# Attention groups of two heads: scores, maxima and exponentials counted per head instead of per pair

## The diff under test

Each of the three semaphores for scores, maxima and exponentials now counts units, two to a group. `shape` and `probs` wait for and signal each unit by itself, and the scores of a group in `scores` wait for the bank of each unit by itself. For the two branches with split operands, the order of the six score products of a group changes from alternating between the heads (product 1 of head 0, product 1 of head 1, product 2 of head 0, ...) to the three products of head 0 and then those of head 1. In the second block's memory attention the scores and the DVE's wait stay by group. Waits elsewhere are only counted anew.

```diff
@@ -1182,7 +1182,7 @@
                         nc.gpsimd.tensor_scalar(p_, p_, g["st"][:, 3, 1:2], g["gates"][1], ALU.mult, ALU.mult).then_inc(att_weight_p, 1)
 
             attention("nsa")
-            pool.wait_ge(att_max, att_stage["nsa"][1])
+            pool.wait_ge(att_max, 2 * att_stage["nsa"][1])
             link(ms(keep[:], 1.0))
             link(ms(keep[:, 0:S:CH], 0.0))
             link(nc.gpsimd.tensor_scalar(centre, eye2[:], -1.0 / HD, None, ALU.add))
@@ -1413,14 +1413,14 @@
 
             def scores(g):
                 n = g["n"]
-                if n >= 2:
-                    pe.wait_ge(att_exp, n - 1)
-                last = scored([(g["s"][w][:, 0:g["N"]], u["q"], u["k"]) for w, u in enumerate(g["units"])])
-                last.then_inc(att_scores, 1)
+                for w, u in enumerate(g["units"]):
+                    if n >= 2:
+                        pe.wait_ge(att_exp, 2 * (n - 2) + w + 1)
+                    scored([(g["s"][w][:, 0:g["N"]], u["q"], u["k"])]).then_inc(att_scores, 1)
 
             def begun(job, name, np_, outs):
                 t, sums_, _, v = job
-                pe.wait_ge(att_exp, max(g["n"] for g in groups[0:att_stage[name][1]] if g["n"] % 2 == t.bank // 2) + 1)
+                pe.wait_ge(att_exp, max(g["n"] for g in groups[0:att_stage[name][1]] if g["n"] % 2 == t.bank // 2) * 2 + 2)
                 pe.wait_ge(att_out, outs)
                 opened(t)
                 for i, p in enumerate(sums_[0][1][0:np_]):
@@ -1641,8 +1641,8 @@
                 n = g["n"]
                 if g is mem1[0]:
                     pe.wait_ge(evac_v, max(x[0].order for x in rw_jobs if x[4] is None) + 1)
-                pe.wait_ge(att_exp, n)
-                scored([(g["s"][w], u["q"], u["k"]) for w, u in enumerate(g["units"])]).then_inc(att_scores, 1)
+                pe.wait_ge(att_exp, 2 * n)
+                scored([(g["s"][w], u["q"], u["k"]) for w, u in enumerate(g["units"])]).then_inc(att_scores, 2)
 
             def mem_turn(g):
                 n = g["n"]
@@ -2102,11 +2102,10 @@
                 n = g["n"]
                 if n >= 4:
                     act.wait_ge(att_turned, n - 3)
-                act.wait_ge(att_max, n + 1)
                 for w in range(2):
-                    last = A(g["P"][w][:, 0:g["N"]], g["s"][w][:, 0:g["N"]], ACT.Exp, scale=-1.0,
-                             bias=g["st"][:, 0, w:w + 1], accum_out=g["st"][:, 2, w:w + 1])
-                last.then_inc(att_exp, 1)
+                    act.wait_ge(att_max, 2 * n + w + 1)
+                    A(g["P"][w][:, 0:g["N"]], g["s"][w][:, 0:g["N"]], ACT.Exp, scale=-1.0,
+                      bias=g["st"][:, 0, w:w + 1], accum_out=g["st"][:, 2, w:w + 1]).then_inc(att_exp, 1)
 
             def attention(name, at=0):
                 g0, g1 = att_stage[name]
@@ -2359,11 +2358,10 @@
                 n = g["n"]
                 if n - mem1[0]["n"] >= 3:
                     act.wait_ge(att_turned, n - 2)
-                act.wait_ge(att_max, n + 1)
                 for w in range(2):
-                    last = A(g["P"][w], g["s"][w], ACT.Exp, scale=-1.0,
-                             bias=g["st"][:, 0, w:w + 1], accum_out=g["st"][:, 2, w:w + 1])
-                last.then_inc(att_exp, 1)
+                    act.wait_ge(att_max, 2 * n + w + 1)
+                    A(g["P"][w], g["s"][w], ACT.Exp, scale=-1.0,
+                      bias=g["st"][:, 0, w:w + 1], accum_out=g["st"][:, 2, w:w + 1]).then_inc(att_exp, 1)
 
             def rp_squares(j):
                 act.wait_ge(mixed, shift_n[6 + j] + 1)
@@ -2745,11 +2743,10 @@
             def shape(g):
                 n = g["n"]
                 N = g["N"]
-                dve.wait_ge(att_scores, n + 1)
                 for w, u in enumerate(g["units"]):
-                    last = V.tensor_tensor_reduce(g["s"][w][:, 0:N], g["s"][w][:, 0:N], u["D"], -u["slope"], 3.0e38,
-                                                  ALU.add, ALU.min, g["st"][:, 0, w:w + 1])
-                last.then_inc(att_max, 1)
+                    dve.wait_ge(att_scores, 2 * n + w + 1)
+                    V.tensor_tensor_reduce(g["s"][w][:, 0:N], g["s"][w][:, 0:N], u["D"], -u["slope"], 3.0e38,
+                                           ALU.add, ALU.min, g["st"][:, 0, w:w + 1]).then_inc(att_max, 1)
 
             def attention(name, at=0):
                 g0, g1 = att_stage[name]
@@ -2757,7 +2754,7 @@
                 def weigh(g):
 
                     st = g["st"]
-                    dve.wait_ge(att_exp, g["n"] + 1)
+                    dve.wait_ge(att_exp, 2 * g["n"] + 2)
                     if g["n"] >= 3:
                         dve.wait_ge(att_weight_p, g["n"] - 2)
                     V.reciprocal(st[:, 3, :], st[:, 2, :]).then_inc(att_share, 1)
@@ -3084,15 +3081,14 @@
                                        ALU.mult, ALU.add).then_inc(mixed, 1)
 
             def mem_shape(g):
-                dve.wait_ge(att_scores, g["n"] + 1)
+                dve.wait_ge(att_scores, 2 * g["n"] + 2)
                 for w in range(2):
-                    last = V.tensor_tensor_reduce(g["s"][w], g["s"][w], zeros[:, :], -1.0, 3.0e38,
-                                                  ALU.add, ALU.min, g["st"][:, 0, w:w + 1])
-                last.then_inc(att_max, 1)
+                    V.tensor_tensor_reduce(g["s"][w], g["s"][w], zeros[:, :], -1.0, 3.0e38,
+                                           ALU.add, ALU.min, g["st"][:, 0, w:w + 1]).then_inc(att_max, 1)
 
             def mem_weigh(g):
                 st = g["st"]
-                dve.wait_ge(att_exp, g["n"] + 1)
+                dve.wait_ge(att_exp, 2 * g["n"] + 2)
                 dve.wait_ge(att_weight_p, g["n"] - 2)
                 V.reciprocal(st[:, 3, :], st[:, 2, :]).then_inc(att_share, 1)
                 dve.wait_ge(att_share, g["n"] + 1)
```

## The computation

```python
s_s = einsum('bqgrd,bgqkd->bgrqk', qc, kg) * scale - slopes * dist_s
p_s = softmax(where(mask_s, s_s, -1e30)) * mask_s
o_s = einsum('bgrqk,bgqkd->bqgrd', p_s, vg)
...
s_w = einsum('bqgrd,bkgd->bgrqk', qc, kwc) * scale - slopes * dist_w
p_w = softmax(where(mask_w, s_w, -1e30)) * mask_w
o_w = einsum('bgrqk,bkgd->bqgrd', p_w, vwc)
o = g[0] * o_c + g[1] * o_s + g[2] * o_w
...
s = einsum('bshd,bmhd->bhsm', q, k) * HEAD_DIM ** -0.5      # memory attention
o = einsum('bhsm,bmhd->bshd', softmax(s), v)
```

## Where the time went without the edit

| | |
|---|---|
| time, median of 3 runs | 2154.44 us (2153.59 to 2158.54) |
| span of the profiled execution | 2152.0 us |
| PE busy | 2029.7 us (94%) |
| DVE busy | 1469.5 us (68%) |
| ACT busy | 944.3 us (44%) |
| POOL busy | 278.5 us (13%) |
| first attention stage (first block) | about 185 to 320 us |
| memory attention of the third block | about 1775 to 1795 us |

### Profiler output for the unedited kernel

How to read it: one execution, slowest core, us unless ns; L and a number is a source line. 1 busy time by engine, 2 the same in 40 slices (tenths; PEclk the granted TensorE clock), 3 DMA queues, 4 the chain that set the end, 5 groups by cost and what they waited for, 6 DMA issues and landing times. The chain is left out here.

```text
span 2152.0 us, 40162 instructions
## 1 busy us (share of the span) xinstructions
PE 2029.7 (94%) x17058; PEld 1282.3 (60%) x17165; DVE 1469.5 (68%) x2208; ACT 944.3 (44%) x1459; POOL 278.5 (13%) x343
## 2 busy tenths in 40 slices
PE   7898889999999998899999999999998989999998
PEld 3566554555588443699845655885565435444776
DVE  4875763788789457665548887986646465786764
ACT  4334764443354674332244343545335345332433
POOL 2321331000001010222210000111012123000000
PEclk9999999999999999999999999999999999999999
DMA  6451002243334311000023333343320021331341
GB/s 146 131 150 52 2 2 79 80 113 102 113 97 126 116 59 60 22 23 4 4 60 97 108 105 104 117 137 99 118 79 21 20 78 40 109 107 55 116 119 64
DMA packets 259223, 173.87 MB, mean 81 GB/s; under 512 B 22529, under 2 KB 254149, under 8 KB 259045
## 3 DMA queue, kind: packets, MB, share of 16 engines
q1 hardware_dynamic: 258138, 170.35, 27.1%
q10 hardware_dynamic: 906, 0.96, 0.2%
HBM read 169.18 MB, written 2.10 MB: 80 GB/s over the span
## 5 line engine op out<-in xcount | busy, mean ns | idle before, releaser
L2658 DVE TENSOR_TENSOR w_lo<-wring,w_hi 128x2048 bf16<-128x2048 f32 (+5 forms) x258 | 438.5, 1709 | 227.2 <-ACT w_hi L2005 224.1
L1289 PE MATMUL banks<-arena,w_hi 128*128 128x512 f16 (+2 forms) x1787 | 520.1, 372 | 10.3 <-DVE arena L2677 5.3
L2005 ACT ACTIVATE w_hi<-wring 128x2048 f16<-128x2048 f32 (+5 forms) x258 | 366.4, 1431 | 323.2 <-DVE wring L2651 150.3
L1289 PE MATMUL banks<-arena,w_lo 128*128 128x512 f16 (+1 forms) x920 | 342.8, 373 | 2.8
L1365 PE MATMUL banks<-arena,w_hi 128*128 128x256 f16 (+1 forms) x1848 | 304.9, 274 | 3.9 <-DVE w_lo L2658 3.9
L1289 PEld LDWEIGHTS banks<-arena,w_hi 128*128 128x128 f16 x1840 | 178.9, 98 | 216.5 <-DVE arena L2677 8.2
L1137 POOL TENSOR_TENSOR arena<-arena,ntmp 128x512 f32<-128x512 f32 (+1 forms) x79 | 101.9, 1290 | 1204.0 <-ACT ntmp L2035 1197.9
L1365 PE MATMUL banks<-arena,w_lo 128*128 128x256 f16 x924 | 252.7, 274 | 0.0
L1289 PE MATMUL banks<-h_hi,w_hi 128*128 128x512 f16 (+1 forms) x536 | 205.3, 383 | 10.9 <-DVE w_lo L2658 6.0
L1289 PE MATMUL banks<-h_hi,w_lo 128*128 128x512 f16 (+1 forms) x536 | 204.7, 382 | 1.9
L1365 PEld LDWEIGHTS banks<-arena,w_hi 128*128 128x128 f16 x1848 | 180.8, 98 | 27.5 <-issue 4.2
(11 more groups left out here) (474 smaller groups left out, 3382.7 us busy)
## 6 DMA issues: line engine op xcount, KB each, us to landing
wring<-in_w_ffn_in SPq DMA_DIRECT2D x68, 512.0 KB, 5.1
wring<-in_w_ffn_out SPq DMA_DIRECT2D x64, 256.0 KB, 3.9
wring<-in_w_ff SPq DMA_DIRECT2D x16, 1024.0 KB, 5.4
wring<-in_rw_w_in SPq DMA_DIRECT2D x11, 1024.0 KB, 5.4
wring<-in_w_in SPq DMA_DIRECT2D x11, 1024.0 KB, 5.2
wring<-in_w_ffn_in SPq DMA_DIRECT2D x40, 256.0 KB, 3.9
wring<-in_w_ff SPq DMA_DIRECT2D x32, 256.0 KB, 3.8
wring<-in_nsa_w_in SPq DMA_DIRECT2D x7, 1024.0 KB, 6.0
```

The costliest lines, as they stand in the source:

```text
L1289: last = mm(v, p[0], p[1], start=(i == 0), stop=(i == len(prods) - 1))
L2005: A(hi, raw, ACT.Copy).then_inc(split_hi, 1)
L2658: V.tensor_tensor(lo_, raw, hi, ALU.subtract).then_inc(split_lo, 1)
```

## Expected

The prediction took a loop across engines to pace the first attention stage before and TensorE to limit it after, for about 0; memory groups gain 2.5 us, so 2154.4 - 2.5 = 2152 us, range 2145 to 2160.

## On the chip

The edit saved 0.57% of the run time.

| | before | after |
|---|---|---|
| time, median of 4 runs | 2154.02 us | 2142.36 us |
| ratio of the times | | 0.9943 (95% interval 0.9930 to 0.9956) |
| span of the profiled execution | 2152.0 us | 2137.9 us |
| PE busy | 2029.7 us | 2026.7 us |
| first product that closes the first attention stage (`finished`) | 340.44 us | 331.00 us |

The change makes the kernel 11.7 us faster. The first attention stage starts 0.1 us later in the trace after (its first score product at 184.08 us, before at 183.98) and ends 9.44 us earlier; the third block's memory attention is 2.5 us shorter. Together that is 11.9 us, which agrees with the measured times. The other 2.2 us between the two profiled spans arise in stretches where both programs are the same, so they are not counted for the change.

What follows compares the result with a forecast made beforehand.

Steps and rivals of the forecast that it cites:

- no difference: Whole kernel: time stays within 0.3% of before, chance 0.53, against 0.27 faster and 0.20 slower.
- The loop of scores, maxima, exponentials, copies and transposes, closed every two groups, paces the stage, and exponentials come 0.65 us earlier at 512 keys: First attention stage: no engine is full, a loop paces it; ACT starting after one maximum brings exponentials about 0.65 us earlier.
- The loop becomes 0.45 us shorter on average over the key counts: First attention stage: exponentials come some 0.45 us earlier on average over key counts, in a loop of about 5 us.
- TensorE's idle time in the stage is mostly waiting for copies, which the change can win back: First attention stage, middle 90 us: TensorE's 10.0 us idle are mostly transposes waiting for ACT's copies; earlier exponentials fill it.
- Three products of one head behind each other lose the overlap of the two heads and cost 12.8 us of TensorE over the first stage's 48 groups: First attention stage: runs of one head take two slots more, 0.27 us on average, 12.8 us over 48 groups.
- TensorE becomes the limit, so the stage's 48 groups come out at about 0: First attention stage: 12.8 us more TensorE work against 13 to 15 us idle; about 0, give or take 5 us.
- Memory groups gain 1.5 us in the first block and 1 us in the third: Memory groups keep their product order and only gain: 1.5 us may go in the first block, about 1 in the third.
- The second block's memory attention gains nothing: Second block's memory groups: paced by the projection around them, so the change gives nothing.
- the charge for the order: First attention stage: 12.8 us more TensorE work over 48 groups, for score products running one head after the other.
- The mistaken step: First attention stage: runs of one head overlap only at the seam between heads, costing 12.8 us of TensorE over 48 groups.

## Looking back

### Why the prediction was wrong

The prediction said 2152 us and "no difference" as the likeliest case; measured were 2142.4 us, 0.57% faster. The cause of the gain is that ACT starts a group's exponentials after one row maximum instead of two. With that wait alone put back to the pair, the first attention stage ended at 340.44 us, as before the change; with the order and the signals of the scores put back instead, it ended at 330.90 us, as with the whole change (331.00).

- **The loop of scores, maxima, exponentials, copies and transposes, closed every two groups, paces the stage, and exponentials come 0.65 us earlier at 512 keys: right at 512 keys.** ACT's start moved from 1.50 to 0.85 us behind the start of the first maximum, and the loop over two groups there fell from 5.05 to 4.37 us, by 0.68 us.
- **The loop becomes 0.45 us shorter on average over the key counts: too much.** A cycle of eight groups, two of each key count, fell from 18.50 to 17.33 us, which is 0.29 us for each of its four turns. The turn that begins with the scores of 384 keys took 4.33 us before and after: TensorE was busy 4.24 us of it already before, so there it was TensorE that set the pace and not the loop.
- **TensorE's idle time in the stage is mostly waiting for copies, which the change can win back: right.** It fell from 10.0 to 4.6 us in the middle 90 us; the transposes' waits for ACT's copies in that stretch fell from 8.6 to 4.6 us.
- **Three products of one head behind each other lose the overlap of the two heads and cost 12.8 us of TensorE over the first stage's 48 groups: wrong, and this step turned the forecast.** Six products of 512 columns took 0.82 us before and 0.83 us after; two of them, one of each head, start at the same time in either order of the program. With the alternating order put back, TensorE's busy time in the middle 90 us was 85.27 instead of 85.40 us and the time 2142.60 instead of 2142.36 us. The cost is zero within what these runs resolve.
- **TensorE becomes the limit, so the stage's 48 groups come out at about 0: wrong, as it follows from the step before.** The first score product of the memory groups behind them moved from 299.2 to 291.8 us: 7.4 us gained. TensorE still idles 4.6 us in 90.
- **Memory groups gain 1.5 us in the first block and 1 us in the third: about right for the earlier exponentials, too small for the outcome.** The first block's part went from 41.3 to 39.2 us, 2.1 us less, the third's from 35.0 to 32.5 us, 2.5 us less. But the granted clock there was 0.96 and 0.95 before and 1.00 after. Against the run in which only the exponentials wait for both maxima again, which had the clock at 1.00 there as well, the gains are 1.5 and 0.9 us. For the third block the prediction left out that the first maxima start earlier as well (0.73 instead of 1.17 us after the scores); with only the order and the signals of the scores put back, that block took 0.6 us longer than with the whole change.
- **The second block's memory attention gains nothing: right.** Its exponentials ran 9.5 us earlier at the first (731.7 to 722.2 us) and still 9.5 us earlier at the last (798.0 to 788.5 us).

Without the charge for the order, the prediction's own terms would have given 2154.4 - 10.8 - 2.5 = 2141 us, with 24 turns of the loop times 0.45 us = 10.8 us. That lies close to the measured 2142.4 us, in part by luck: the loop gave 7.4 us instead of 10.8, and the two memory attentions 4.6 us instead of 2.5.

The mistaken step took for granted that TensorE starts its products in the order of the program, one line for both halves of the array. The rows that it rested on showed only that an alternating order overlaps; they could not show that another order does not.

### What to carry to other kernels

Where a group of several independent units passes from engine to engine, look at how long the next engine waits for the last unit: if a loop through those engines paces the stage, one count per unit can shorten the loop by up to the length of a unit (here by 0.68 us at 512 keys), and here it cost nothing that could be measured. Read the gain from the loop (start of one step to the start of the same step a turn later), not from the busy shares of the whole stage, of which none was full here; and read it turn by turn, as a turn in which one engine is already full (here 4.24 of 4.33 us) gains nothing. And before charging a new instruction order with lost overlap, see whether the operands lie on different partitions: here, in runs of three products on partitions 0 to 63 and 64 to 127, the order of the program was not the order of the starts.

### What the runs showed of the hardware

Products on partitions 0 to 63 and on 64 to 127 ran in pairs although the program put three of one half ahead of the three of the other, with a wait between them: the first two products started together at 225.94 us, and all six were over 0.83 us later; one alone takes 0.38 us, and plain products of that size start 0.21 us apart. So the first product of the second run overtook two that stood ahead of it. The last 40 of the 48 groups all show such pairs.

The Trainium skill, on the page "TensorE: Matmul & The Clock Gate", in the section on packing small matmuls, has two statements on this. Products on different row groups run at the same time, with starts about 4 ns apart: the trace agrees that they run at the same time, as two products together took 0.40 us here and one takes 0.38 us. Matmuls start and end strictly in program order: by that rule the six would have taken about 1.22 us (an estimate: four steps of 0.21 us and one length of 0.38 us), and the trace, with 0.83 us, does not agree; the measurement decides. The Trainium skill's page "TensorEngine Tiling (Array Packing)", under its key properties, has it that different tiles can execute their weight loads and matmuls in parallel; the two products that took 0.40 us together agree.
